# Fewer and larger transfers for the turning rows and the convolution's phases, denominators inverted on ScalarE, and an input projection four units deep in PSUM

### Which function is being tuned?

```python
h = rmsnorm(x, norm1_w)
q, k, v, conv_in, gate_logits = split(h @ w_in)
q = partial_rope(rmsnorm(q, q_norm_w), cos, sin)   # 24 heads of 64; 16 of the 64 turn
k = partial_rope(rmsnorm(k, k_norm_w), cos, sin)
# three groups of 8 heads, dilation 1, 4, 16, band of 64 to either side:
#   o_g = (exp(s) @ v) / den_g,  lse_g = m + log(den_g)
attn = sum_g softmax_g(lse) * o_g                  # = sum of numerators / sum of denominators
y_a = attn @ w_o_attn
a, b = split(conv_in)
u = depthwise_conv(a * sigmoid(b), conv_w, conv_b) # 31 taps, 512 channels
y_b = silu(layernorm(u)) @ w_pw_conv
x = x + (sigmoid(ga) * y_a + sigmoid(gb) * y_b) @ w_out
gt, up = split(rmsnorm(x, norm2_w) @ w_ffn_in)
x = x + (silu(gt) * up) @ w_ffn_out
```

### What was edited?

Six things are done together.

1. The channels of a chunk are permuted on the host so that the turning rows of its two heads lie together in partitions 48 to 79, and `CHUNKS` becomes [0, 1, 4, 5], [2, 3, 6, 7]. The copies out are then one of 64 rows and four of 16 rows for q, and the same for k; the copies back are one each. Twelve transfers per half replace 48, with the same bytes.
2. The channels of the convolution are permuted so that four groups of 32 go in one transfer: 16 and 16 transfers replace 64 and 64.
3. The reciprocals leave VectorE. ScalarE takes Ln and then Exp with scale -1 of the denominators, eight tiles of 128x2x512 in 16 instructions: those of the first half of the heads one per step in the last attention half, the rest after it.
4. The input projection uses all eight PSUM banks, four units deep; it waits for the drains before it starts, and the convolution waits for the last product.
5. In the layer norm VectorE does ten chunks whole (subtract and multiply) and GpSimd six.
6. The tile of the first gate moves to memory of its own, so that ScalarE no longer waits for `s_uct` ahead of the first branch's gates.

```diff
-CHUNKS = [[0, 4, 1, 5], [2, 6, 3, 7]]
+CHUNKS = [[0, 1, 4, 5], [2, 3, 6, 7]]
...
-    ga_t = fv(A_R2 + 6656, 1024).rearrange("p (a t) -> p a t", a=2)
+    ga_t = fv(A_WC, 1024).rearrange("p (a t) -> p a t", a=2)
...
-    MUL_DVE = [i for i in range(16) if i % 3 == 2]
-    MUL_POOL = [i for i in range(16) if i % 3 != 2]
+    LN_POOL = [1, 4, 7, 9, 12, 14]
+    LN_DVE = [i for i in range(16) if i not in LN_POOL]
...
+            rows = slice(2 * (hi % 2), 2 * (hi % 2) + 2)
+            for qk, T in ((0, qT), (1, kT)):
+                e.wait_ge(s_qn, 16 * hi + 8 * (qk + 1))
+                if qk == 0 and hi > 0:
+                    e.wait_ge(s_scat, 32 * hi)
+                r0 = 64 * qk
+                e.dma_start(out=rx[r0:r0 + 64, :], in_=T[48:80, rows, :]).then_inc(s_gat, 16)
+                e.dma_start(out=ry[r0:r0 + 16, :], in_=T[56:64, rows, :]).then_inc(s_gat, 16)
+                e.dma_start(out=ry[r0 + 16:r0 + 32, :], in_=T[48:56, rows, :]).then_inc(s_gat, 16)
+                e.dma_start(out=ry[r0 + 32:r0 + 48, :], in_=T[72:80, rows, :]).then_inc(s_gat, 16)
+                e.dma_start(out=ry[r0 + 48:r0 + 64, :], in_=T[64:72, rows, :]).then_inc(s_gat, 16)
             e.wait_ge(s_ro, 4 * (hi + 1))
...
+            e.dma_start(out=qT[48:80, rows, :], in_=rx[0:64, :]).then_inc(s_scat, 16)
+            e.dma_start(out=kT[48:80, rows, :], in_=rx[64:128, :]).then_inc(s_scat, 16)
...
-                for b in range(4):
-                    e.dma_start(out=U[32 * f:32 * f + 32, 4 * cc + b, 4:516], in_=uph[32 * b:32 * b + 32, cc, f, :]).then_inc(s_ud[cc], 16)
+                e.dma_start(out=U[32 * f:32 * f + 32, 4 * cc:4 * cc + 4, 4:516], in_=uph[:, cc, f, :]).then_inc(s_ud[cc], 16)
...
-                for b in range(4):
-                    e.dma_start(out=ucT[32 * b:32 * b + 32, cc, f, :], in_=ucph[32 * f:32 * f + 32, 4 * cc + b, :]).then_inc(s_uct, 16)
+                e.dma_start(out=ucT[:, cc, f, :], in_=ucph[32 * f:32 * f + 32, 4 * cc:4 * cc + 4, :]).then_inc(s_uct, 16)
...
-                par = u % 2
+                par = u % 4
                 if u == 0:
                     e.wait_ge(s_p, NSTEP)
+                    e.wait_ge(s_acc, 96)
...
-                if u >= 2:
-                    e.wait_ge(s_u, u - 1)
+                if u == 3:
+                    e.wait_ge(s_vt, NSTEP)
+                if u >= 4:
+                    e.wait_ge(s_u, u - 3)
...
                 if k == 0:
-                    e.wait_ge(s_acc, 96)
+                    e.wait_ge(s_u, 16)
...
+        def inverse(half, i):
+            tb, d = i // 2, AD[:, 1, 2 * half:2 * half + 2, tk(i // 2)]
+            if i % 2 == 0:
+                e.wait_ge(s_acc, 80 + 16 * half)
+                e.activation(out=d, in_=d, func=AF.Ln).then_inc(s_dl, 1)
+            else:
+                e.wait_ge(s_dl, 4 * half + tb + 1)
+                e.activation(out=d, in_=d, func=AF.Exp, scale=-1.0).then_inc(s_rec, 1)
...
+                if g == 2 and n >= HALF0[5] + 2:
+                    inverse(0, n - HALF0[5] - 2)
...
-        e.wait_ge(s_uct, 1024)
         for c in range(8):
             gate_a(0, c, (0, 2, 4, 6)[c % 4])
+        e.wait_ge(s_uct, 256)
         for c in range(8):
             gate_b(0, c, (0, 2, 4, 6)[c % 4])
...
-            if u < 4:
-                e.reciprocal(out=AD[:, 1, :, tk(u)], in_=AD[:, 1, :, tk(u)]).then_inc(s_rec, 1)
```

97 lines of the change are left out of this document (45 added, 52 removed).

### What did one profiled run look like?

How to read it: one execution, slowest core, us unless ns; L and a number is a source line. 1 busy time by engine, 2 the same in 40 slices (tenths; PEclk the granted TensorE clock), 3 DMA queues, 4 the chain that set the end, 5 groups by cost and what they waited for, 6 DMA issues and landing times.

```text
span 1456.6 us, 20296 instructions; the slowest of 8 cores (1449.1 to 1456.6 us)
## 1 busy us (share of the span) xinstructions
PE 1219.5 (84%) x7208; PEld 588.9 (40%) x7208; DVE 559.0 (38%) x633; ACT 498.0 (34%) x739; POOL 233.8 (16%) x237
## 2 busy tenths in 40 slices
PE   3596799939998574495609999999999999999999
PEld 0143464426644451142304444444444444444444
DVE  4742333524433549950522224345123321233124
ACT  3595367815596231023522232333110011100110
POOL 0111400322003402401413212211000010001000
PEclk9998799969999787797859999999999999999999
DMA  9512402114111220017322301031521052100417
GB/s 283 81 29 35 81 4 45 25 34 74 31 30 26 38 55 0 10 37 128 70 72 91 59 0 58 1 87 25 84 38 29 1 88 44 30 15 7 81 46 199
DMA packets 40960, 79.02 MB, mean 54 GB/s; under 512 B 6816, under 2 KB 12960, under 8 KB 39328
## 3 DMA queue, kind: packets, MB, share of 16 engines
q0 software_dynamic: 19888, 37.53, 15.9%
q1 hardware_dynamic: 20976, 40.20, 10.3%
HBM read 93.22 MB, written 8.39 MB: 70 GB/s over the span
## 4 chain that ended last, share of the span: by engine, by line
PE 65%; SPq 11%; issue 6%; DVE 5%; ACT 5%; DMA 5%; POOL 4%; ACTq 0%; DVEq 0%; POOLq 0%
PE ps_all L597 10%; PE ps_all L582 10%; PE ps_all L579 10%; PE ps_all L375 5%; PE ps_all L494 4%; PE ps_all L545 3%; PE ps_all L486 3%; PE ps_all L360 3%; SPq L293 3%; SPq L285 3%; SPq L305 2%; DMA arena<-arena 2%; SPq L286 2%; DMA arena<-xT 2%; PE ps_all L390 2%
## 5 line engine op out<-in xcount | busy, mean ns | idle before, releaser
L360 PE MATMUL ps_all<-arena 128*128 128x512 bf16 x768 | 186.0, 386 | 14.2 <-DVE arena L790 13.4
L748 ACT ACTIVATE arena<-ps_all 128x512 f32<-128x512 f32 x88 | 52.6, 597 | 358.0 <-PE ps_all L579 358.0
L579 PE MATMUL ps_all<-arena 128*128 128x512 bf16 x704 | 166.8, 380 | 2.3 <-DVE arena L944 2.3
L582 PE MATMUL ps_all<-arena 128*128 128x512 bf16 x704 | 167.6, 381 | 0.0
L597 PE MATMUL ps_all<-arena 128*128 128x512 bf16 x704 | 152.4, 379 | 0.0
L944 DVE TENSOR_TENSOR arena<-ps_all,arena 128x512 bf16<-128x512 f32 x88 | 60.8, 692 | 238.4 <-PE ps_all L582 237.1
L360 PEld LDWEIGHTS ps_all<-arena 128*128 128x128 bf16 x768 | 75.1, 99 | 111.5 <-issue 26.5
L821 DVE SCALAR_TENSOR_TENSOR arena<-ps_all,vecs_sb,arena 128x512 bf16<-128x512 f32 x96 | 71.8, 750 | 103.1 <-ACT arena L639 102.7
L375 PE MATMUL ps_all<-arena 128*128 128x256 bf16 (+1 forms) x848 | 106.9, 289 | 0.0
L579 PEld LDWEIGHTS ps_all<-arena 128*128 128x128 bf16 x704 | 68.9, 98 | 85.6 <-issue 2.8
L582 PEld LDWEIGHTS ps_all<-arena 128*128 128x128 bf16 x704 | 69.2, 98 | 84.4 <-issue 2.2
(11 more groups left out here) (108 smaller groups left out, 1480.6 us busy)
## 6 DMA issues: line engine op xcount, KB each, us to landing
arena<-arena SPq DMA_DIRECT2D x416, 32.0 KB, 1.9
arena<-w_fi POOLq DMA_DIRECT2D x44, 256.0 KB, 4.6
arena<-xT SPq DMA_DIRECT2D x8, 1024.0 KB, 23.4
arena<-w_in_c POOLq DMA_DIRECT2D x32, 256.0 KB, 10.0
outT<-arena SPq DMA_DIRECT2D x32, 256.0 KB, 3.2
arena<-xT SPq DMA_DIRECT2D x3, 2048.0 KB, 13.0
arena<-w_fo POOLq DMA_DIRECT2D x22, 256.0 KB, 11.4
arena<-w_in_c POOLq DMA_DIRECT2D x2, 2048.0 KB, 16.3
```

The lines of the kernel that those rows point to most:

```text
L360: mm = e.matmul(psb[i % 4], lhsT=wsl[:, j, kc, :], rhs=hT[:, kc, tk(tb)], start=(kc == 0), stop=(kc == 7))
L579: mm = e.matmul(GT, lhsT=wff[:, sg, kc, :], rhs=hT[:, kc, tk(tb)], start=(kc == 0), stop=(kc == 7))
L582: mm = e.matmul(UP, lhsT=wff[:, sg + 1, kc, :], rhs=hT[:, kc, tk(tb)], start=(kc == 0), stop=(kc == 7))
```

### How long did it take before?

| | us |
|---|---|
| median of three runs | 1458.93 |
| lowest, highest | 1458.12, 1460.49 |
| the profiled execution | 1458.28 |
| its span, slowest core | 1456.6 |
| spans of all cores | 1449.1 to 1456.6 |
| TensorE busy | 1219.5 (84%) |
| VectorE, ScalarE, GpSimd busy | 559.0, 498.0, 233.8 |

### Did it help?

Faster: a run takes 8.9% less time than it did.

| | before | after |
|---|---|---|
| median | 1459.26 | 1329.01 |
| lowest, highest | 1458.12, 1460.49 | 1327.24, 1331.81 |
| the profiled execution, its span (us) | 1458.28, 1456.6 | 1329.25, 1327.5 |
| spans of all cores | 1449.1 to 1456.6 | 1317.4 to 1327.5 |
| TensorE busy | 1219.5 (84%) | 1205.3 (91%) |

Each column is from four executions; the median of 1458.93 ahead of the prediction is that of three of them. The ratio is 0.9109, 95% interval 0.9091 to 0.9127, that is 130 us less. The forecast was 1314, with a range of 1302 to 1338. That range holds the time, but it was drawn around several rivals too; the forecast's own range, 1305 to 1324, does not hold it. The forecast is 15 us too low, and those 15 us are what the experiments are about. The slowest core is number 7 (before: 5), and the spans of the cores now lie 10 us apart, where it was 7.5.

What follows compares the result with a forecast made beforehand. Matmuls were taken to bound the kernel wherever TensorE is fed, other engines in a few holes. Savings of 59.2, 9.6, 3.0, 44.8, 7.4 and 22.1 less 1.5 make 144.6: 1458.3 to 1313.7 us, own range 1305 to 1324.

Steps and rivals of the forecast that it cites:

- Turning rows, 59.2: Attention's three odd halves: VectorE's idle time before its first turning falls to 7.0 us each, saving 59.2 us.
- Last half, 9.6: Last attention half: rows are copied back before TensorE arrives, so its 9.61 us wait goes.
- Clock, 3: Attention: TensorE's matmuls restart slowly after long holes; four holes gone or cut save 3 us (0 to 5).
- Input projection, 44.8: Convolution's input projection: never starved after the last drain, 55.4 us instead of 100.1, saving 44.8 us.
- Nor ScalarE's inversion alone: Input projection: moving the reciprocals to ScalarE would not remove the waits without deeper PSUM banks; no separate size.
- The deeper banks alone would not do it: Input projection: four-unit PSUM depth would not remove the waits with reciprocals still on VectorE; no separate size.
- Convolution start, 7.4: Hole before the convolution's statistics: fewer copy issues, landing taken as 6.5 us, save 7.4 us (bounds 12 or none).
- The phase copies queue behind the weight load: Rival at the convolution's start: no gain there and 1.6 us of new wait, 1323 us, chance 0.12.
- Layer norm and gates, 22.1: Before the fifth gate chunk: gates skip the 64-copy wait, normalisation becomes the limit, saving 22.1 us (17 to 29).
- The second chunk, 1.5: Start: a second weight chunk ahead of the wait for the last input costs 1.5 us (0 to 3).
- Table reloads: Rival: Ln and Exp on ScalarE reload their table each time, 1.28 us before each, 1333 us, chance 0.02.
- One engine for the large copies: Rival in attention: the reshaped turning-row transfers run on one DMA engine, above 1600 us, chance 0.02.

Runs made afterwards that it cites:

- The undone part: The changed kernel with the 48 small turning-row copies per half and the old channel order back, all else as changed: 1392.68 us.
- the six corrections: The changed kernel with later weight loads in two places, spaced merging, one early weight chunk, old norm division and moved drain wait: 1306.13 us.

### Why was the prediction right or wrong?

- **Turning rows, 59.2: right, 58.9.** The three idle times came out as 6.3, 7.8 and 7.2 us for the 7.0 taken between the bounds of 5.2 and 8.8; that the middle was hit to 0.3 us is in part luck. The undone part gives 64 us. "2 to 3 us of waiting remain in each group" is too low: 3.7, 6.5 and 3.4 us do, 13.5 in all.
- **Last half, 9.6: mis-sized, 5.1.** The step was "the copies back ... 5.2 us (bounds 4 and 9)" and the arrival "with 3 us to spare". Undisturbed they take 6.6 us from the first of the two issues (the run with later weight loads), so the sum of issue, packets and completion was fair. Beside GpSimd's eight weight loads they take 11.4 (10.74 from the second issue), past the upper bound. TensorE also arrives 1.2 us earlier than in the sum, 22.1 us after VectorE's first turning and not 23.3. The sentence "GpSimd's weight loads ... could eat them" named the cause and gave it no price.
- **Clock, 3: about right by the table, too small by the rows.** The table has 3.7 with all else in it. But TensorE's waits around the three odd halves fall by 53.0 us only (66.5 to 13.5), and 58.9 were gained there; the other 5.9 are TensorE running faster between the same two points, and the prediction's way of counting put them with the turning rows.
- **Input projection, 44.8: mis-sized, 40.1.** Two steps failed. "One of its 1.26 us instructions on top": true on five cores (2.48 us taps, which is 1.35 + 1.13), false on three, where VectorE was shut out for 8.5 us more. That is the 1.54 us hole. And the start: the sum had 55.4 us of matmuls at full clock, but the wait for the drains, 2.59 us, lowers the clock to 0.52 for the next 6 us; the first 16 matmuls take 6.0 us, not 3.46. That is 2.5 us, and 0.4 more pass between the last drain and the first matmul. 1.5 + 2.5 + 0.4 = 4.4 of the 4.7. The moved wait of the six corrections shows the second as well as the row does: without the pause the same matmuls run at full clock.
- **"Nor ScalarE's inversion alone": wrong.** Two banks give 1332.67. The first product came at 496.85, 10.7 us after the last drain as the sum had it (11.2); what was wrong was that two units, without the wait for the drains, bridge most of it. "The deeper banks alone would not do it" is right, 1362.59.
- **Convolution start, 7.4: mis-sized, 2.3.** "I take 6.5" for the landing; it was 11.45, towards the 16.3 us of the weight load and the rival in which the copies queue behind it. The fewer issues saved what was said, the landing gave it back. With the load out of the way it takes 3.7, so the better bound was there for the move of one line.
- **Layer norm and gates, 22.1: right, 21.9.** The path was the one foreseen: the norm ends the hole, with VectorE's last multiplication done at 630.56, 30 us after the last statistics. The prediction put the gain down to the gate that no longer waits for 64 copies. The fewer copies alone would have brought about 17 us of it, so the two parts cover each other here; the new division brings nothing, and costs 1.1 us in the hole. That the two engines hardly overlap here holds: GpSimd's subtractions take 1.7 us and VectorE's two-input ones 1.6 to 1.75, for 1.26 and 0.68 alone.
- **The second chunk, 1.5: mis-sized, 2.8.** The run without it gives back 2.6. It was priced by its bytes at 4.11 MB in 12 us; the bound of 3 held.
- **Rivals.** Table reloads did not occur: ScalarE's last ten inversions end at 494.78 and take 1.04 to 1.06 us each, with no load between them. One engine for the large copies did not happen, nor were these slow by themselves. "The phase copies queue behind the weight load" came true: it was priced at 9 us over the forecast (1323), and 5.1 came. The time of 1329 is its price and those of three steps that no rival had, the copies back beside a load, the clock behind the pause and VectorE shut out.

- **The signs named.** VectorE's idle time of 7 us and the hole of about 23 us (22.96) came as said. TensorE's waits in attention are not under 12 us but 18.0 (1.63, 2.02, 1.65, 4.81, 1.18, 2.19 and 4.54), the last half's is not zero, the projection has one hole on three cores, and the statistics' is 11.1 us and not 5 to 7. Of the two signs that the prediction set against itself, the first came true: the large copies landed 10.7 and 11.45 us after their issue, over the 8 named. The second did not: the first product came at 496.85 us, before the end of TensorE's fourth unit at 502.9.

On contention between VectorE and GpSimd the Trainium skill, "SBUF — State Buffer", section on who interferes with whom, says that a VectorE instruction with two SBUF inputs and a GpSimd one that reads SBUF contend for a port pair that only one of them can hold. The norm here agrees with that, 1.7 for 0.68 us. In the merging three cores show 8.5 us of it, with an unbroken row on GpSimd, so one instruction per turn, as the prediction took it, is no upper bound.

The Trainium skill, "DMA: Bandwidth & Descriptors", section on queues, rings and completion order, says that each DMA engine takes turns between its queues, one packet at a time. By that a short transfer should not wait for all of a long one. Here it nearly did: the 2 MB load was issued at 546.77 and took 16.8 us, to about 563.6, and the last copy, issued at 550.47, landed at 561.92, after three times the 3.73 us that it takes alone. No run here shows how the turns were taken.

### What carries over to other kernels?

Count the transfers before the bytes, and then look at what stands on the other queue at the moment the few large ones go: a weight load that nobody needs yet can hold up the few copies on the path, and a wait ahead of it gave 7 us in one place and 10 in another. Where VectorE's work with two SBUF inputs is on the path, do not let GpSimd run a long row beside it without waits in between, and look at all cores, as it showed on three of eight. Before adding PSUM depth, see whether the next stage's first matmul has to wait for something that it did not wait for before; a 2.6 us pause cost as much again in clock.

### What did the runs show of the hardware?

- A copy of 128 KB on SyncE's queue took 3.6 to 3.8 us alone and 10.9 to 11.7 beside a 2 MB load on GpSimd's queue, on all eight cores; one of 256 KB took 6.0 to 6.2 us alone and 9.1 to 11.0 beside eight loads of 256 KB.
- VectorE's taps and GpSimd's row had two outcomes with the same program: alternation (2.48 us, row 25.3 us) or exclusion until the row's end (9.85 us, row 19.7). Which one comes differs from core to core; with waits between GpSimd's instructions the taps took 1.35 us on 24 cores of 24.
- The reciprocal of 128x2048 f32 takes 12.94 us on VectorE; Ln and Exp of the same 2048 elements are four instructions of 1.05 us on ScalarE.
- A pause of 2.59 us on TensorE left the granted clock at 0.52 for the next 6 us, and a pause of 0.50 us in the same place left the matmuls at full speed. Behind a hole of 3.66 us the first matmul still ran in 0.38 us on the slowest core, and only about 2 us later was the clock at 0.50.
- The mean granted clock was 0.82 in one profiled execution for 16 us in which TensorE was busy, on four cores of one die (0.82 to 0.84; the other die 0.96), and stayed at 1.00 in the kernel that differs from it only in the norm. What brings it about stays open.
